# A two-network kernel: second mixer interleaved with its projection, routers for both token tiles, dense feed-forward kept feature-major

## The diff under test

The projection of the second network is cut into 20 units (8 whole chunks, and 12 halves of the six chunks that serve tokens and context). They stand in TensorE's order between the steps of the mixers: 4 while the filters of Hyena are formed, 6 in its two convolutions, 1 behind its norm, 3 in Fourier, 6 in HGRN. ScalarE empties each unit's bank. The context's norm and the short convolution move behind the filters. All 16 modulation chunks now stand in HGRN's loop of 16 steps. The routers take the logits feature-major, turn them with two small products and pick for both token tiles in the same instructions; the selection of slots comes before the weights; the clearing of the sums moves ahead of the routers; in the 8-expert layer the gathered tokens are handed on in four parts and the selection is turned after half of the first block's up products. The dense feed-forward starts the next group's up products ahead of the down product of the last one and leaves its result feature-major in PSUM, and the next norm begins with each part of the residual.

```diff
     a, b, c = columns(w1), columns(w3), rows(w2)
     out = []
-    for g in range(0, len(a), 2):
-        two = range(g, min(g + 2, len(a)))
-        for n in two:
-            out += [a[n:n + 1], b[n:n + 1]]
-        for n in two:
-            out.append(c[n:n + 1])
-    return out
+    for g in range(len(a)):
+        out += [a[g:g + 1], b[g:g + 1]]
+        if g:
+            out.append(c[g - 1:g])
+    return out + [c[-1:]]
...
+IN2_ORDER = [0, 1, 2, 13, 5, 6, 9, 10, 7, 8, 3, 4, 11, 12]
...
-    parts.append(columns(i["w_in_2"][0]))
+    parts.append(columns(i["w_in_2"][0])[IN2_ORDER])
...
-                if evac.count:
-                    a.wait_ge(*evac.all())
-                if pe_done.count:
-                    a.wait_ge(*pe_done.all())
+                if after is None:
+                    a.wait_ge(*dve_done.all())
+                    a.wait_ge(*small_in.all())
+                    if evac.count:
+                        a.wait_ge(*evac.all())
+                    if pe_done.count:
+                        a.wait_ge(*pe_done.all())
                 for k in range(n_tiles):
+                    if after is not None and k % 2 == 0:
+                        a.wait_ge(*after[k // 2])
                     act(sq[:, k, :], src[:, k, :], ACT.Square).then_inc(*act_done.next())
             squares = act_done.count - n_tiles
...
+            if l == 1:
+                clear_sums()
...
+        def dense_ffn(groups, whole, gate):
+            up1, up3, down = [None] * groups, [None] * groups, [None] * groups
+            s0, g0 = silu_at.count, gated.count
+            def ups(g):
+                @block.tensor
+                def _(pe):
+                    if g == 0:
+                        pe.wait_ge(*evac.all())
+                    if g >= 2:
+                        pe.wait_ge(gated.handle, g0 + g - 1)
+                    for i, at in enumerate((up1, up3)):
+                        w = take(pe).rearrange("p (k f) -> p k f", k=KD)
+                        for f in range(2):
+                            for k in range(KD):
+                                if g == i == f == 0:
+                                    pe.wait_ge(act_done.handle, whole + k + 1)
+                                last = mm(b2[2 * (g % 2) + i][:, f, :], w[:, k, f * 128:f * 128 + 128],
+                                          hT[:, k, 0:S], start=k == 0, stop=k == KD - 1)
+                        last.then_inc(*used.next())
+                        at[g] = used.all()
+                @block.scalar
+                def _(a):
+                    a.wait_ge(*up1[g])
+                    if g >= 2:
+                        a.wait_ge(gated.handle, g0 + g - 1)
+                    act(G1[:, g % 2, :], bank[2 * (g % 2)][:, :], ACT.Silu).then_inc(*silu_at.next())
+                @block.vector
+                def _(v):
+                    v.wait_ge(silu_at.handle, s0 + g + 1)
+                    v.wait_ge(*up3[g])
+                    if g >= 2:
+                        v.wait_ge(*down[g - 2])
+                    tt(gT[:, g % 2, :], G1[:, g % 2, :], bank[2 * (g % 2) + 1][:, :], ALU.mult)\
+                        .then_inc(*gated.next())
+            def downs(g):
+                @block.tensor
+                def _(pe):
+                    pe.wait_ge(gated.handle, g0 + g + 1)
+                    w = take(pe).rearrange("p (k d) -> p k d", k=2)
+                    for d in range(KD):
+                        for k in range(2):
+                            last = mm(b2[4 + d // 2][:, d % 2, :], w[:, k, d * 128:d * 128 + 128],
+                                      gT[:, g % 2, k * S:k * S + S], start=g == k == d % 2 == 0,
+                                      stop=g == groups - 1 and d % 2 == k == 1)
+                        if g == groups - 1 and d in (1, 3, 5):
+                            last.then_inc(*pe_done.next())
+                    last.then_inc(*used.next())
+                    down[g] = used.all()
+            for g in range(groups):
+                ups(g)
+                if g:
+                    downs(g - 1)
+            downs(groups - 1)
+            @block.vector
+            def _(v):
+                for n in range(4):
+                    if n < 3:
+                        v.wait_ge(pe_done.handle, pe_done.count - 2 + n)
+                    else:
+                        v.wait_ge(*down[groups - 1])
+                    add_residual(bank[4 + n], n, gate).then_inc(*dve_done.next())
+            return [(dve_done.handle, dve_done.count - 3 + n) for n in range(4)]
...
+        def logits(n_e, name, whole):
+            at = VEC_AT[name][0]
+            t0 = rows_turned.count
             @block.tensor
             def _(pe):
                 pe.wait_ge(*evac.all())
+                for k in range(KD):
+                    pe.wait_ge(act_done.handle, whole + k + 1)
+                    half = HALVES[k % 2]
+                    last = mm(bank[0][half, 0:S], vec[:, at + k * n_e:at + k * n_e + 64], hT[:, k, 0:S],
+                              start=k < 2, stop=k >= KD - 2)
+                last.then_inc(*pe_done.next())
+            @block.vector
+            def _(v):
+                v.wait_ge(*pe_done.all())
+                cp(lgT, bank[0][:, 0:S]).then_inc(*turn_in.next())
+            def rows_of(t):
+                @block.tensor
+                def _(pe):
+                    for k in range(KD):
+                        last = turn(bank[2 + 2 * t + k // 4][:, k % 4 * 128:k % 4 * 128 + 128],
+                                    hT[:, k, t * 128:t * 128 + 128], ident)
+                    last.then_inc(*rows_turned.next())
+            rows_of(0)
+            @block.tensor
+            def _(pe):
+                pe.wait_ge(*turn_in.all())
                 for t in range(2):
-                    for k in range(KD):
-                        if t == 0:
-                            pe.wait_ge(act_done.handle, whole + k + 1)
-                        last = mm(bank[t][:, 0:n_e], hT[:, k, t * 128:t * 128 + 128],
-                                  weights[:, k * n_e:k * n_e + n_e], start=k == 0, stop=k == KD - 1)
+                    last = mm(bank[1][:, t * n_e:t * n_e + n_e], lgT[:, t * 128:t * 128 + 128],
+                              C("halfident")[:, 0:n_e])
                 last.then_inc(*pe_done.next())
-        m8, idx = carve(B0 + 32, [8]), carve(B0 + 40, [8])
-        def one_hot_pair(val, hot0, hot1, n):
-            iota = C("iota")[:, 0:n]
-            link(nc.vector.max(m8, val))
-            link(nc.vector.max_index(i8u[:, :], m8, val))
-            link(cp(idx, i8u[:, :]))
-            link(ts(hot0, iota, idx[:, 0:1], None, ALU.is_equal))
-            link(ts(hot1, iota, idx[:, 1:2], None, ALU.is_equal))
+            rows_of(1)
+            @block.scalar
+            def _(a):
+                for t in range(2):
+                    a.wait_ge(rows_turned.handle, t0 + t + 1)
+                    for d in range(2):
+                        act(htok[:, t, d * 512:d * 512 + 512], bank[2 + 2 * t + d][:, :], ACT.Copy)\
+                            .then_inc(*evac.next())
+            return bank[1][:, 0:2 * n_e].rearrange("p (t e) -> p t e", t=2)
...
+        def largest(val):
+            for t in range(2):
+                nc.vector.max(m8[:, t, :], val[:, t, :]).then_inc(*dve_done.next())
+            nc.vector.wait_ge(*dve_done.all())
+            for t in range(2):
+                nc.vector.max_index(i8u[:, t, :], m8[:, t, :], val[:, t, :]).then_inc(*dve_done.next())
+            nc.vector.wait_ge(*dve_done.all())
+            link(cp(idx, i8u[:, :, 0:2]))
+        def both_hot(val, n):
+            largest(val)
+            h = hot[:, :, :, 0:n]
+            iota = C("iota")[:, 0:n].unsqueeze(1).unsqueeze(1).to_broadcast([128, 2, 2, n])
+            link(tt(h, iota, along(idx, n), ALU.is_equal))
+            link(tt(ind2[:, :, 0:n], h[:, :, 0, :], h[:, :, 1, :], ALU.add))
+            return dve_done.all()
...
+                link(tt(lg, raw, across(V("router_b"), 2), ALU.add))
+                picked_at.append(both_hot(lg, E1))
+            ranks(E1)
+            @block.vector
+            def _(v):
+                link(tt(ex, m8[:, :, 0:2], along(m8[:, :, 0], 2), ALU.subtract))
+            @block.scalar
+            def _(a):
+                a.wait_ge(*dve_done.all())
+                act(ex, ex, ACT.Exp).then_inc(*act_done.next())
+            ex_at = act_done.all()
+            def combine():
+                h = hot[:, :, :, 0:E1]
+                nc.vector.wait_ge(*ex_at)
+                link(tt(total, ex[:, :, 0], ex[:, :, 1], ALU.add))
+                link(nc.vector.reciprocal(total, total))
+                link(tt(ex, ex, along(total, 2), ALU.mult))
+                link(tt(h, h, along(ex, E1), ALU.mult))
+                link(tt(comb[:, :, 0:E1], h[:, :, 0, :], h[:, :, 1, :], ALU.add))
+            return combine
...
+        def ranks(E):
+            both = ind2[:, :, 0:E]
```

(209 more changed lines are left out.)

345 lines of the change are left out of this document (119 added, 226 removed).

## The computation

```python
def swiglu(h, w1, w3, w2):
    return (jax.nn.silu(h @ w1) * (h @ w3)) @ w2
...
        if l % 2 == 0:
            f = swiglu(h, ffn_w1[l // 2], ffn_w3[l // 2], ffn_w2[l // 2])
        else:
            f = moe_swiglu(h, router_w[l // 2], router_b[l // 2], moe_w1[l // 2], moe_w3[l // 2], moe_w2[l // 2])
        x = x + gate * f
...
        hx = modulate(rmsnorm_2(x, norm1_g[layer]), mod_x[0], mod_x[1])
        hc = modulate(rmsnorm_2(ctx, norm1_g[layer]), mod_c[0], mod_c[1])
        zx = hx @ w_in[layer]
        zc = hc @ w_in[layer]
        q_c, v_c, g_c, dirs_c = hgrn2_inputs(zc[..., hg_lo:hg_hi], lower_bounds[layer])
        s_f, s_b, o_c = hgrn2_bidir(q_c, v_c, dirs_c, s_zero, s_zero)
        q_x, v_x, g_x, dirs_x = hgrn2_inputs(zx[..., hg_lo:hg_hi], lower_bounds[layer])
        _, _, o_x = hgrn2_bidir(q_x, v_x, dirs_x, s_f, s_b)
        x = x + mod_x[2] * mixer_output(zx, o_x, g_x, *mix_params)
...
    probs = jax.nn.softmax(h.astype(jnp.float32) @ router_w.astype(jnp.float32), axis=-1)
    sel = probs + router_b.astype(jnp.float32)
    group_score = lax.top_k(sel.reshape(N, N_GROUPS, EXPERTS_PER_GROUP), TOP_K)[0].sum(-1)
    best_group = jnp.argmax(group_score, axis=-1)
```

## The kernel as it stood

| | |
|---|---|
| time, median of 3 | 2797.11 us (2791.68 to 2800.32) |
| profiled execution | 2793.94 us, its span 2791.8 us |
| busy share of the span | PE 89%, PE weight load 54%, DVE 21%, ACT 15%, POOL 1% |
| chain that ended last | PE 82%, DVE 8%, DMA 5%, ACT 3%, issue 2% |
| read from HBM | 656.58 MB, 236 GB/s over the span |
| the first lines of the chain | PE bank L426 80%, DMA ring<-stream_dram 5%, DVE arena L665 1%, DMA hT<-pos_dram 1%, DVE arena L3047 1% |

### One profiled run, no edit

One profiled execution on the slowest core, in us unless ns is written; L12 is line 12 of the kernel. 1 busy time (PEld: TensorE's weight loads), 2 busy tenths in 40 slices (PEclk: granted clock), 3 DMA queues, 4 the chain that ended last, 5 costly groups with the idle time before them and its releaser, 6 DMA issues.

```text
span 2791.8 us, 37547 instructions
## 1 busy us (share of the span) xinstructions
PE 2494.3 (89%) x15464; PEld 1518.8 (54%) x15465; DVE 587.6 (21%) x1217; ACT 432.3 (15%) x842; POOL 35.1 (1%) x28
## 2 busy tenths in 40 slices
PE   5998899998999879999999999999879865668996
PEld 3787677776787664444444444444464544543433
DVE  1234220112324230001001000100130238431212
ACT  1123110001222111001011110101120123120001
POOL 0001100000002000000000000000000000000000
PEclk7999999999999889999999999999989887879998
DMA  6335444442335527998998999899822322039994
GB/s 283 136 123 210 168 166 148 153 150 106 134 138 198 206 97 306 393 385 324 394 386 338 375 383 390 324 382 391 330 79 83 125 91 90 20 118 392 388 376 166
DMA packets 91276, 659.06 MB, mean 236 GB/s; under 512 B 10032, under 2 KB 11184, under 8 KB 11568
## 3 DMA queue, kind: packets, MB, share of 16 engines
q1 hardware_dynamic: 89280, 649.11, 59.7%
q10 hardware_dynamic: 1904, 8.56, 0.8%
HBM read 656.58 MB, written 1.05 MB: 236 GB/s over the span
## 4 chain that ended last, share of the span: by engine, by line
PE 82%; DVE 8%; DMA 5%; ACT 3%; issue 2%; SPq 0%; ACTq 0%; DVEq 0%
PE bank L426 80%; DMA ring<-stream_dram 5%; DVE arena L665 1%; DMA hT<-pos_dram 1%; DVE arena L3047 1%; PE bank L2130 1%; DVE arena L3096 1%; DVE xT L770 0%; PE bank L2136 0%; PE bank L1021 0%; ACT L750 0%; ACT arena L747 0%; ACT hT L680 0%; PE bank L1580 0%; SPq L446 0%
## 5 line engine op out<-in xcount | busy, mean ns | idle before, releaser
L426 PE MATMUL bank<-ring,arena 128*64 128x512 f32 (+3 forms) x5888 | 1132.5, 529 | 27.8 <-DMA ring<-stream_dram 25.5
L426 PEld LDWEIGHTS bank<-ring,arena 128*64 128x64 f32 (+1 forms) x5888 | 455.8, 139 | 682.8 <-issue 621.5
L426 PE MATMUL bank<-hT,ring 128*128 128x256 f32 (+1 forms) x2432 | 582.9, 402 | 21.2 <-ACT hT L680 14.3
L426 PEld LDWEIGHTS bank<-hT,ring 128*128 128x128 f32 x2432 | 468.5, 193 | 134.2 <-issue 74.2
L426 PE MATMUL bank<-arena 64*64 64x64 f32 (+7 forms) x4784 | 340.7, 261 | 75.2 <-DVE arena L3096 32.9
L426 PEld LDWEIGHTS bank<-arena 64*64 64x64 f32 (+4 forms) x4784 | 286.5, 158 | 145.6 <-issue 67.1
L2177 DVE TENSOR_TENSOR arena<-arena,bank 128x512 f32<-128x512 f32 x28 | 19.3, 688 | 787.6 <-PE bank L426 787.6
L426 PE MATMUL bank<-arena,const 128*128 128x256 f32 (+3 forms) x268 | 82.0, 463 | 65.6 <-ACT arena L643 32.0
L426 PE MATMUL bank<-arena,ring 128*128 128x256 f32 (+3 forms) x592 | 130.4, 384 | 1.7 <-issue 1.7
L426 PEld LDWEIGHTS bank<-arena,ring 128*128 128x128 f32 (+3 forms) x592 | 105.7, 182 | 25.5 <-issue 4.6
L2163 ACT ACT_TABLE_LOAD x28 | 35.9, 1283 | 483.7 <-PE bank L426 483.7
(11 more groups left out here) (359 smaller groups left out, 1195.5 us busy)
## 6 DMA issues: line engine op xcount, KB each, us to landing
ring<-stream_dram SPq DMA_DIRECT2D x618, 1024.0 KB, 7.3
arena<-late_dram ACTq DMA_DIRECT2D x1, 2432.0 KB, 10.4
const<-const_dram ACTq DMA_DIRECT2D x1, 1794.0 KB, 16.5
xT<-x_dram ACTq DMA_DIRECT2D x1, 1024.0 KB, 10.1
late<-late_dram ACTq DMA_DIRECT2D x1, 1024.0 KB, 5.0
hT<-ctx_dram ACTq DMA_DIRECT2D x1, 1024.0 KB, 12.9
out<-arena SPq DMA_DIRECT2D x2, 512.0 KB, 2.6
vec<-vec_dram ACTq DMA_DIRECT2D x1, 936.0 KB, 7.7
```

The costliest lines, as they stand in the source:

```text
L426: return nc.tensor.matmul(out, lhsT, rhs, start=start, stop=stop)
```

## Expected

TensorE was taken to bound the kernel nearly everywhere except the second mixer, where it waits for VectorE and ScalarE. Savings of 27 + 11 - 2 + 6 + 12 + 9 + 5 = 68 us gave 2729 us, range 2695 to 2763 us.

## Measured

The edit saved 3.3% of the run time.

The changed kernel takes 2703.05 us (median of 4 runs, 2697.94 to 2708.62) against 2795.06 us for the kernel before (median of 4). The ratio is 0.9666, with a 95% interval of 0.9654 to 0.9679, so the medians differ by 92 us. The forecast was 2729 us with a range of 2695 to 2763 us: right in direction and within the range, and 26 us too cautious.

A forecast was written before the change was run, and what follows sets the result against it.

The forecast's parts named there:

- the overlap: Second network: projection laid into the mixers' waits, largest term; about 267 us to HGRN's loop becomes 240, about 27 saved.
- the packing of the units: Projection and mixers: units of about 7 us in 4 to 6 us gaps, ScalarE's emptying, some 15 us idle; 240 us estimated.
- Full clock for the mixers' own products: Second network's mixers: projection and about 55 us of other products need about 193 us of TensorE at full clock.
- The context's norm ahead of the projection: Second network: this norm no longer delays the projection; two norms took 22.8 us, so about 11 us saved.
- The modulation chunks in HGRN's loop: Second network, HGRN's loop: the chunks fit under VectorE and cost about 2 us.
- The dense layer: End of the dense layer: last sum, turning and most of the residual go; 6.7 us fall to about 1, 6 saved.
- The first router: First network's router: saves about 9 us, with no breakdown given.
- the second router: Logits to clearing, 22.1 us: one pass saves about 7, logits about 2.5, cleared sums and later weights about 3; 12 total.
- The earlier handing on in the 8-expert layer: 8-expert layer: handing on earlier saves about 5 us.
- The last expert layer keeps the earlier start in full: Last expert layer: weights bound it, so an earlier start there is kept in full; no separate size given.
- The other side, 2809 us: Slower case: all 20 units overflow their gaps, emptying delays each chain step 4 us more; gives back 80 us, near 2809.

## Review

### Why the prediction was right, and where its sizes were off

**The main cause, the overlap.** The prediction said that the largest gain comes from laying the projection's products into the waits of the second network's mixers. That is right, and an experiment shows it: with all 20 projection units ahead of the mixers again and everything else as changed, the kernel took 2753.43 us instead of 2703.05 us, so 50 of the 92 us hang on the interleaving: TensorE works on the projection while the mixers' steps on VectorE and ScalarE run, instead of before them. A second one shows that it is the units and not the norm that moved with them: with the context's norm alone put back, the kernel took 2703.61 us. Between these two kernels, which both have the context's norm ahead and differ in the place of the units and of the short convolution, projection and mixers took 261.3 us one after the other and 213.5 us laid together. Of these 47.8 us, 37 are idle time of TensorE that is gone.

**The step that was mis-sized: the packing of the units.** The prediction gave this stretch 240 us, so 27 us saved out of 267. It took 226.2 us and saved 40.9. TensorE's work was foreseen well (about 193 us at full clock, 191.5 us measured). The allowance for idle time was too large: 47 us, measured 34.7 us. It came from three worries. One, that the context's norm and the short convolution leave TensorE some 15 us idle, was right (one wait of 16.4 us). The two others, units of 7 us in gaps of 4 to 6 us and ScalarE that must empty each unit before it goes on with the chain, got the other 32 us; 18.3 us were measured. Of these TensorE waited 5.7 us for VectorE in HGRN and 7.6 us for ScalarE in six short waits. The last 4.9 us, at the end of the stretch, are where the worry about ScalarE came true. The chain of waits there:

```profile
2216.45 16.14 PE bank L425 x80
2232.61 0.60 ACT arena L2754
2233.23 1.28 ACT L3102
2234.52 2.00 ACT arena L3102 x2
2236.53 0.96 ACT arena L3213
```

ScalarE was done with the chain's step before (L3165) at 2226.30 us, but in its order the emptying of this unit (L2754) stood next. So it sat until TensorE had finished the unit at 2232.59 us, and the chain's next step, which in the kernel before followed at once, began 6.9 us later. TensorE, with the unit done, then still waited for that step. So the unit in this place was not hidden at all. Elsewhere units ran into the mixers' own products with no loss of TensorE's time: around Hyena's convolutions it worked for 64.6 us without a wait.

**Full clock for the mixers' own products.** The prediction priced them at the upper level and was right to: the granted clock over the stretch was 0.94, where the mixers alone had 0.75. For the same 676 products TensorE was busy for 189.3 us laid together and for 200.0 us one after the other, so up to 10.7 of the 47.8 us come with the clock, about a fifth. Where TensorE mostly waits, the clock is worth less. With the units ahead of the mixers and useless products in 18 of the places, the granted clock of the mixers rose from 0.73 to 0.88 and the product that forms Hyena's filters fell from 7.21 to 3.71 us. Yet the stretch only became 3.7 us shorter, net of what the useless products cost, and the kernel took 2751.40 us against 2753.43 us. The Trainium skill (TensorE: Matmul & The Clock Gate, "Part 1: The HAM clock gate (the "warmup" mystery)") says that a TensorE without work runs at 1.2 GHz and a busy one at 2.4 GHz. The halving of the filter product agrees.

**The context's norm ahead of the projection, 11 us forecast.** The way to the first unit became 13.4 us shorter. As a net gain it is nothing: with the norm back ahead, that way was 13.5 us longer and the later stretch 12.7 us shorter. The prediction had both sides (its 15 us of idle time in the packing), but in two different terms, and did not set them against each other. TensorE's wait for the chain through this norm and the short convolution was 16.4 us, and 6.9 us with the norm back ahead.

**The modulation chunks in HGRN's loop, 2 us of cost forecast.** The chunks cost nothing there. From the loop's start to ScalarE's last step ahead of the output projection it took 100.4 us with 4 chunks, 98.0 us with 16 and all units ahead of the mixers, and 99.1 us in the changed kernel. What made this stage 1.4 us longer (103.6 to 105.0 us) is the clearing of the sums. The change moved it here, and TensorE waits 2.7 us for it. The sum had counted its leaving the router as a saving and had no term for where it lands. The 1.2 us between the two kernels with 16 chunks lie in one piece behind the loop (12.1 against 10.7 us), whose first 16 products took 3.58 us in the changed kernel and 2.11 us in the other, at a granted clock of 0.73 and 0.84 over the piece.

**The dense layer, 6 us forecast, 10.1 measured.** The 6.7 us of summing, turning and residual were read rightly: the tail between the last down product and the next norm's sum fell from 7.2 us to nothing, as ScalarE squares each part while TensorE still finishes the next. What was missed lies ahead of that tail: TensorE's last down product ended 2.6 us later than now (644.4 us, now 641.8 us). From 424.9 us on it was busy for 218.7 us and waited 0.9 us, of which 0.85 us for the last gate; now it is busy for 216.9 us without a wait.

**The first router, 9 us forecast, 15.7 measured; the second, 12 forecast, 12.8 measured.** The first had no working of its own. In the 8-expert layer the path from the counting product to the first gathering also held about 20 small VectorE steps for slots, weights and overflow (1036.99 to 1041.23 us) and the selection with its weights (to 1044.52 us). The weights' and the overflow's part of both now stands behind the first selection. From the end of the counting product to the gathering it went from 7.7 us to 3.3 us. That 4.4 us is most of what the forecast lacked. In the second router 7 us were forecast for picking in one pass, 2.5 for the logits and 3 for the clearing and the later weights. The logits and the picking, without the weights now, gave 7.8 us, the clearing and the wait ahead of it 2.6 us, the counting product 1.3 us and the steps behind it 1.2 us. But the 2.6 us of the clearing were not saved, as they come back ahead of the output projection. The first network's clearing is hidden: there it starts at 971.4 us, within 43.5 us of TensorE's work.

**The earlier handing on in the 8-expert layer, 5 us forecast, 4.2 measured.** The size was right, but the handing on was the smaller part. In the kernel before, TensorE waited in this layer 1.8 us once for ScalarE to hand on the gathered tokens, and 1.4 us three times for VectorE's adding up, ahead of the turn of the next selection. Both kinds of wait, 6.0 us together, are gone, and the layer as a whole is 4.2 us shorter. The second went because the change turns the selection later, after half of a block's up products, and no run changed one without the other.

**The last expert layer keeps the earlier start in full.** That was right: from the gathering to the end it took 299.0 us before and 297.7 us now.

**Not foreseen: 3.3 us lost** between the 8-expert layer and the positions, told below.

**The other side, 2809 us, if every unit overflowed its gap and ScalarE's emptying delayed each step of the chain by 4 us more,** did not come about. It asked for 80 us in 20 places; TensorE's waits for ScalarE in this stretch, the one at its end included, are 12.5 us. Units did overflow gaps, but such a gap costs only the excess: from the first product of Hyena's convolutions to the norm behind them it took 40.4 us before and 65.2 us now, so 24.9 us more for six units of about 7 us.

In sum, 68 us were forecast and 95.6 us appeared between the two traces. Of the 28 us that the forecast lacked, 14 are the packing (12 of them the idle allowance), 7 the first router and 4 the dense layer. Smaller terms, among them 2.3 us in layer 1's mixer that nobody forecast, come to 6 us more, and the 3.3 us lost stand against them.

### What to carry to other kernels

When a dense block of products and a chain of small dependent steps follow one another, price their interleaving from two figures: TensorE's busy time in both together, and the waits that no piece can stand beside, because they lie ahead of what the pieces need or behind one another on the same engine. Here the first gave 191.5 of 226.2 us, and one such hole of 16.4 us was nearly half of the rest. A norm moved off the front of such a block is worth nothing if it lands as another unfilled link in the chain: look at what stands beside it there. Look too at the order on the engine that empties the pieces: the one unit whose emptying stood ahead of a ready step of the chain delayed it by 6.9 us. A busier TensorE's higher clock is a by-product, worth at most 10.7 of 47.8 us here, and no reason to give it useless work, which changed the kernel's time by 2 us in 2753, less than its runs differ among themselves. And a step taken off one path must be looked for on the next: here the clearing of the sums left the router and stood ahead of the output projection.

### What the runs showed that was not expected

Between the end of the 8-expert loop and the turning of its sums TensorE had everything that it waits for at 1977.73 us and began at 1981.21 us. The view of who waited for whom, for the changed kernel from 1975 to 1983 us:

```profile
PEld bank L1785 <- issue: 6.6, 1, 6.6
PE bank L1785 <- issue: 5.8, 1, 5.8
```

In the kernel before, the same products began 0.2 us after VectorE's last step (2010.19 us after a step at 2009.98 us). The DMA queues in the changed kernel from 1976.5 to 1981.5 us, within this wait:

```profile
q8 instruction: 1, 0.02, 1.7%
q14 instruction: 1, 0.01, 0.7%
```

In the kernel before no packet of an instruction queue falls into its wait from 2008.5 to 2010.5 us. The three other runs of the changed code have both: waits of 3.46, 3.31 and 3.61 us, and two packets. So instructions seem to be fetched here, just behind a loop, and the change of the program ahead of it shifted what had to be fetched. The Trainium skill (Runtime: NRT & Kernel Launch, "Instruction fetch mechanics") says that a taken branch to a page that is not at hand stalls the engine for a DMA fetch. The packets fit that, but they lie near 1978.3 us, almost 3 us before TensorE begins, the view does not tell for which engine they are, and no run shows whether a branch was taken or changed the code's place alone. So the cause is argued and not shown.

The second thing is the clearing of the sums in the second network. It left the router's path and landed on another. VectorE's last step of HGRN (L3390), the clearing (L1820) and the output projection in the changed kernel:

```profile
2338.55 1.23 DVE L3390 TENSOR_TENSOR hT<-arena 128x1024 f32<-128x1024 f32 x1
2340.57 1.76 DVE L1820 MEMSET arena<- 128x2048 f32 x1 [0.79 <-DVE hT L3390]
2342.55 2.90 PE L425 MATMUL bank<-hT,ring 128*128 128x256 f32 x6 [9.59 <-issue]
```

The same place in the kernel before, where nothing stands between them:

```profile
2423.15 1.23 DVE L3216 TENSOR_TENSOR hT<-arena 128x1024 f32<-128x1024 f32 x1
2424.47 2.04 PE L426 MATMUL bank<-hT,ring 128*128 128x256 f32 x4 [6.93 <-issue]
```

From the end of VectorE's step to the first product it is now 2.8 us instead of 0.1 us. The output projection waits for VectorE's whole count of steps, which includes the clearing, though it does not use what is cleared. In the kernel before the clearing with the wait ahead of it took 2.6 us of the second router, so its move gave nothing in this network. A place where VectorE has time and nobody waits for its count would give these 2.7 us; no run tried one.
